# The first block's rows of both MLPs: own buffers, and a norm within the mixer's last tile

## The diff under test

The first block of each MLP gets buffers of its own for its four tiles of rows (`fx`), for the normed rows (`fhm`) and for the squares (`fjunk`), at places that the mixer's end leaves free. `sp_first` loads them from the SyncE program of the mixer's last tiles, and their norm and transposes are placed within the last tile by `FIRST` (MLP 0) or by an earlier `m_norm_time` (MLP 1). The SBUF addresses of the MLP's buffers move, as do its PSUM banks: W1 uses banks 2 to 4, W2 banks 6, 7 and 0, 1, the transposes bank 5, or for the first block one that the mixer's rotation gives. The MLP waits for each buffer's or bank's own last user rather than for the mixer's last residual add. The small state outputs of mixer 0 are stored a tile earlier; the weight slices are issued at other places.

```diff
-        self.hTm = [new("hTm%d" % k, 2048, BF16) for k in range(2)]
-        self.act = new("act", 8192, BF16)
-        self.xn = [new("xn%d" % k, 1024) for k in range(2)]
-        self.xr = [new("xr%d" % k, 1024) for k in range(2)]
-        self.gff = new("gff", 1024)
-        self.gfin = new("gfin", 1024)
-        o = c[0]
-        self.rt = [new("rt%d" % k, 512) for k in range(2)]
-        self.hm = at("hm", o, 512, BF16)
-        self.junkm = at("junkm", o + 512, 512, BF16)
-        assert c[0] <= self.pers0
+        self.hTm = [at("hTm%d" % k, o, 2048, BF16) for k, o in enumerate((33144, 37280))]
+        self.gff = at("gff", 35192, 1024)
+        self.gfin = at("gfin", 36216, 1024)
+        self.act = at("act", 39328, 8192, BF16)
+        self.xn = [at("xn%d" % k, 47520 + 1024 * k, 1024) for k in range(2)]
+        self.xr = [at("xr%d" % k, 49568 + 1024 * k, 1024) for k in range(2)]
+        self.rt = [at("rt%d" % k, 51616 + 512 * k, 512) for k in range(2)]
+        self.hm = at("hm", 51616, 512, BF16)
+        self.junkm = at("junkm", 52128, 512, BF16)
+        assert 52128 + 512 <= self.pers0
+        self.fx = [[at("fx%d_%d" % (l, x), o, 1024) for x, o in enumerate(oo)]
+                   for l, oo in enumerate(((21056, 22080, 24640, 25664), (0, 1024, 2048, 3072)))]
+        self.fhm = [at("fhm%d" % l, o, 512, BF16) for l, o in enumerate((30072, 4096))]
+        self.fjunk = [at("fjunk%d" % l, o, 512, BF16) for l, o in enumerate((30584, 4608))]
...
-TM = (1000.0, 1800.0)
-TO = 1520.0
+TM = (STEP * (NT - 1) + 110.0, STEP * (NT - 1) + 110.0 + 464.0 + 26.0 * 8 + 46.0 + 56.0)
+TO = TM[0] + 464.0 + 56.0
...
+FIRST = {"ssm": (91.0, 96.36, 97.1, 109.71), "rsm": (91.0, 97.0, 99.0, 103.0), "hm": (91.5, 96.62, 97.5, 104.0),
+         "trm": (93.5, 100.62, 101.0, 102.0), "hTm": (96.35, 97.0, 109.70, 109.75)}
+
+
+def m_step_time(bl, bi, x, step, dt):
+
+    if bl[0].l == 0 and bi == 0:
+        return STEP * (NT - 1) + FIRST[step][x]
+    return m_norm_time(bl, bi, x) + dt
+
+
 def m_norm_time(bl, bi, x):
 
     if bi == 0:
-        return bl[0].t0 - 12 + 3.0 * x
+        return bl[0].t0 - 24 + 5.0 * x
     p = bl[bi - 1]
     return p.t0 + p.w1 + 7.5 + x * (p.w2 - 9) / bl[bi].nt
+
+
+def m_banks(u):
+
+    return (6, 7) if u % 2 == 0 else (0, 1)
+
+
+def m_bank_back(q, K, l, banks):
+
+    for b in banks:
+        back = (K.ra if b < 2 else K.rb).back if l == 0 else K.ro.back
+        q.wait_ge(back[b][0], *back[b][1])
...
-            bank = k3 % 3
+            bank = 2 + k3 % 3
             if k3 >= 3:
                 q.wait_ge("relu", l, k3 - 3)
+            else:
+                m_bank_back(q, K, l, (bank,))
...
-            banks = (4, 5) if u % 2 == 0 else (6, 7)
+            banks = m_banks(u)
             for f in range(32):
                 yield b.t0 + b.w1 + b.w2 * (x * 32 + f) / (32 * b.nt)
                 if f == 0 and u >= 2:
                     q.wait_ge("xra", l, u - 2, 1)
+                elif f == 0:
+                    m_bank_back(q, K, l, banks)
...
-    pb16 = K.ps[3][:, :].bitcast(BF16)
     for b in bl:
         for x in range(b.nt):
             u = b.u0 + x
-            yield m_norm_time(bl, b.bi, x)
+            yield m_step_time(bl, b.bi, x, "trm", 0)
             q.wait_ge("hm", l, u)
-            if u > 0:
-                q.wait_ge("hTm", l, u - 1)
+            if b.bi == 0:
+                bank = (K.ra, K.ro)[l].take(q, "trm", (l, u), ("hTm", (l, u)))
+            else:
+                bank = q.S.bank[("trm", l, u)] = 5
+                if u > 4:
+                    q.wait_ge("hTm", l, u - 1)
+                else:
+                    m_bank_back(q, K, l, (5,))
+            pb16 = K.ps[bank][:, :].bitcast(BF16)
+            hm = m.fhm[l] if b.bi == 0 else m.hm
             for k in range(8):
-                ins = e.transpose(pb16[:, k * b.n:(k + 1) * b.n], m.hm[0:b.n, k * 128:(k + 1) * 128], m.identb[0:b.n, 0:b.n])
+                ins = e.transpose(pb16[:, k * b.n:(k + 1) * b.n], hm[0:b.n, k * 128:(k + 1) * 128], m.identb[0:b.n, 0:b.n])
             q.then_inc(ins, "trm", l, u)
...
+            if k3 == 0 and l == 0:
+                q.wait_ge("S", NT - 1, 1)
+                q.wait_ge("o_shift_p")
+            if k3 == 0 and l == 1:
+                q.wait_ge("hb0", NOB - 1)
+                q.wait_ge("ytr", NT - 1)
+                q.wait_ge("o_lru_p")
+                q.wait_ge("o_lru_s")
+            q.then_inc(e.activation(m.rt[k3 % 2][:, 0:b.cols], K.ps[2 + k3 % 3][:, 0:b.cols], AF.Relu), "relu", l, k3)
             k3 += 1
...
-            t = m_norm_time(bl, b.bi, x)
-            yield t - 4
-            q.wait_ge("xn%d" % (u % 2), l, u)
-            m_begin(q, l)
-            if b.bi > 0:
+            yield m_step_time(bl, b.bi, x, "ssm", -4)
+            xn, junk = m.xn[u % 2], m.junkm
+            if b.bi == 0:
+                q.wait_ge("xf%d" % x, l)
+                xn, junk = m.fx[l][x], m.fjunk[l]
+            else:
+                q.wait_ge("xn%d" % (u % 2), l, u)
+                m_begin(q, l)
                 q.wait_ge("act", l, 32 * b.bi - 1)
             if u > 1:
                 q.wait_ge("rsem", l, u - 2)
-            ins = e.activation(m.junkm[0:b.n, :], m.xn[u % 2][0:b.n, :], AF.Square, accum_out=K.smc(SS + u % 2, 1, 0, b.n))
+            elif l == 0:
+                q.wait_ge("h", NT - 1)
+                q.wait_ge("b", NT - 1)
+                q.wait_ge("bo", NT - 1)
+            else:
+                q.wait_ge("ho", NT - 1)
+            ins = e.activation(junk[0:b.n, :], xn[0:b.n, :], AF.Square, accum_out=K.smc(SS + u % 2, 1, 0, b.n))
             q.then_inc(ins, "ssm", l, u)
-            yield t + 1
+            yield m_step_time(bl, b.bi, x, "hTm", 1)
             q.wait_ge("trm", l, u)
             if b.bi > 1:
                 q.wait_ge("w1p", l, 32 * (b.bi - 1) - 1)
             out = m.hTm[b.bi % 2][:, :].rearrange("p (k c) -> p k c", c=512)[:, :, x * 128:x * 128 + b.n]
-            src = K.ps[3][:, :].bitcast(BF16)[:, 0:8 * b.n].rearrange("p (k c) -> p k c", c=b.n)
+            src = K.bk("trm", l, u)[:, :].bitcast(BF16)[:, 0:8 * b.n].rearrange("p (k c) -> p k c", c=b.n)
...
+            elif f == 0 and l == 0:
+                q.wait_ge("ds", NT - 1, 1)
+                q.wait_ge("o6", NT - 1, 1)
+                q.wait_ge("o7", NT - 1, 1)
+            elif f == 0:
+                q.wait_ge("yr", NOB - 1)
+                q.wait_ge("mix", NT - 1)
+                q.wait_ge("ym", NT - 1)
+                q.wait_ge("o_conv_p")
+            if l == 0 and b.bi == 0 and f == 23:
+                q.wait_ge("oy", NT - 1)
...
-    yield TM[l] - 16
-    m_begin(q, l)
-    if l == 0:
-        for nm in ("o_pool_p", "o_shift_p", "o_wkv_p"):
-            q.wait_ge(nm)
-    q.then_inc_dma(e.dma_start(out=m.gff[:, :], in_=dr["ff_g"][l]), "gf", l)
-    if l == 1:
-        for nm in ("o_conv_p", "o_lru_p"):
-            q.wait_ge(nm)
-        q.then_inc_dma(e.dma_start(out=m.gfin[:, :], in_=dr["fin_g"]), "gfn")
-    for b in bl:
+    for b in bl[1:]:
         for x in range(b.nt):
             u = b.u0 + x
             yield max(m_norm_time(bl, b.bi, x) - 7.5, m_norm_time(bl, b.bi, x - 2) - 1.9 if x > 1 else -100.0)
             r, n = tile_rows(u)
             m_stored(q, l, r)
-            if u > 1:
+            if u > 5:
                 q.wait_ge("hm", l, u - 2)
+            else:
+                m_begin(q, l)
+                q.wait_ge("o_wkv_p") if l == 0 else q.wait_ge("o_conv_p")
             q.then_inc_dma(e.dma_start(out=m.xn[u % 2][0:n, :], in_=src[r:r + n, :]), "xn%d" % (u % 2), l, u)
+
+
+def sp_first(q, K, l, tiles):
+
+    m, e, dr = K.m, q.e, K.dr
+    src = (dr["xm1"], dr["xm3"])[l]
+    for x in tiles:
+        m_stored(q, l, 128 * x)
+        if x == 0 and l == 0:
+            q.wait_ge("h", NT - 1)
+        if x == 0 and l == 1:
+            q.wait_ge("pu", NT - 1)
+        if x == 2 and l == 0:
+            q.wait_ge("kp2", NT - 1)
+            q.wait_ge("vt", NT - 1, 1)
+            q.wait_ge("psh")
+        q.then_inc_dma(e.dma_start(out=m.fx[l][x][:, :], in_=src[128 * x:128 * x + 128, :]), "xf%d" % x, l)
+    if 0 not in tiles:
+        return
+    if l == 0:
+        q.wait_ge("py", NT - 1)
+    else:
+        q.wait_ge("zx", NOB - 1, 1)
+        q.wait_ge("mix", NT - 1)
+    q.then_inc_dma(e.dma_start(out=m.gff[:, :], in_=dr["ff_g"][l]), "gf", l)
...
     if i == NOB - 1:
+        yield b.t0 + 18
+        sp_first(q, K, 1, range(4))
...
+    if i == NT - 2:
+        q.wait_ge("ec", NT - 1)
+        q.then_inc_dma(e.dma_start(out=dr["o_pool_p"].rearrange("p (j w) -> p j w", w=15),
+                                   in_=m.EP[:, :].rearrange("p (j w) -> p j w", w=143)[:, :, 0:15]), "o_pool_p")
+        q.wait_ge("psh")
+        q.then_inc_dma(e.dma_start(out=dr["o_shift_p"], in_=m.pc[:, 36:56]), "o_shift_p")
+        sp_first(q, K, 0, (0, 1))
+    if i == NT - 1:
+        sp_first(q, K, 0, (2, 3))
...
-    yield TM[0] - 15
```

(57 more changed lines are left out.)

## The computation

```python
def rmsnorm(x, g):
    xf = x.astype(jnp.float32)
    y = xf * lax.rsqrt(jnp.mean(xf * xf, -1, keepdims=True) + NORM_EPS) * g.astype(jnp.float32)
    return y.astype(x.dtype)
...
    for layer in range(DEPTH):
        ...
            x = x + y @ prm['ev_w_out'][i]      # layer 0: pooling and RWKV-7 mixer; layer 1: gMLP and RG-LRU
        ...
        hf = rmsnorm(x, prm['ff_norm_g'][layer])
        x = x + jnp.square(jax.nn.relu(hf @ prm['ff_w1'][layer])) @ prm['ff_w2'][layer]
    y = rmsnorm(x, prm['final_norm_g'])
```

## The kernel as it stood

| | before |
|---|---|
| device time, median of 3 (us) | 3044.13 |
| lowest and highest (us) | 3026.09, 3286.7 |
| profiled execution (us) | 3030.99 |
| its span, slowest core (us) | 3029.5 |
| spans of all cores (us) | 2996.5 to 3029.5 |
| mean granted TensorE clock of the cores | 0.866 to 0.876 |
| busy in the span: PE, DVE, ACT, POOL (us) | 2414.4, 1154.6, 875.4, 1053.1 |
| L1608, W1 matmuls x2560 (us) | 470.3 |
| L1621, W2 matmuls x2176 (us) | 483.4 |

### Its profile

The page is one execution under the profiler, slowest core; times in us unless marked ns, Lnnn a source line. Parts: engine busy times, 40 slices in busy tenths (PEclk is TensorE's granted clock), DMA queues, the critical chain, the costliest instruction groups (busy, mean ns, idle before and its releaser), DMA issues.

```text
span 3029.5 us, 78474 instructions; the slowest of 8 cores (2996.5 to 3029.5 us)
## 1 busy us (share of the span) xinstructions
PE 2414.4 (80%) x32568; PEld 1663.9 (55%) x32568; DVE 1154.6 (38%) x1715; ACT 875.4 (29%) x1770; POOL 1053.1 (35%) x1253
## 2 busy tenths in 40 slices
PE   1878888888888888878479989981388846998998
PEld 1757777777777777767334444431255523444444
DVE  1355666666666666653201010001266630201111
ACT  1222333333333333232122222201255523222321
POOL 2354444444444444441131324310133213242431
PEclk7778889889899889787689999995688877998999
DMA  9212000000000000040292020177923263101111
GB/s 131 58 74 48 24 24 24 24 24 24 24 24 24 24 24 24 9 79 17 58 176 73 23 82 22 49 153 136 24 81 96 91 134 81 64 24 67 45 50 49
DMA packets 68412, 172.60 MB, mean 57 GB/s; under 512 B 31520, under 2 KB 33184, under 8 KB 62432
## 3 DMA queue, kind: packets, MB, share of 16 engines
q1 hardware_dynamic: 61584, 119.87, 16.8%
q0 software_dynamic: 6480, 47.71, 9.5%
HBM read 176.62 MB, written 38.65 MB: 71 GB/s over the span
## 4 chain that ended last, share of the span: by engine, by line
PE 64%; DVE 10%; issue 10%; DMA 5%; SPq 4%; POOL 2%; ACT 2%; another core or an unknown queue 2%; DVEq 0%; ACTq 0%; POOLq 0%
PE ps L1608 15%; PE ps L1621 14%; PE ps L1037 10%; PE ps L487 5%; DMA xn<-xm 2%; PE ps L1468 2%; PE ps L1198 2%; PE ps L1175 2%; SPq L2307 2%; SPq L2248 1%; DVE G L1115 1%; PE ps L1267 1%; DVE xc L2150 1%; DMA xm<-xro 1%
## 5 line engine op out<-in xcount | busy, mean ns | idle before, releaser
L1621 PE MATMUL ps<-w,act 128*128 128x512 bf16 (+1 forms) x2176 | 483.4, 383 | 0.0
L1608 PE MATMUL ps<-hTm,w 128*128 128x512 bf16 (+1 forms) x2560 | 470.3, 346 | 6.9 <-ACT hTm L1681 2.8
L1733 POOL TENSOR_TENSOR act<-rt 128x512 bf16<-128x512 f32 (+1 forms) x320 | 287.6, 901 | 301.5 <-ACT rt L1655 299.8
L1608 PEld LDWEIGHTS ps<-hTm,w 128*128 128x128 bf16 x2560 | 221.4, 99 | 255.0 <-issue 15.8
L1621 PEld LDWEIGHTS ps<-w,act 128*128 128x128 bf16 (+1 forms) x2176 | 214.8, 100 | 254.3 <-issue 7.8
L1655 ACT ACTIVATE rt<-ps 128x512 f32<-128x512 f32 (+1 forms) x320 | 167.1, 523 | 419.6 <-PE ps L1608 391.7
L1790 DVE SCALAR_TENSOR_TENSOR hm<-xn,sm,gff 128x1024 bf16<-128x1024 f32 (+1 forms) x34 | 43.6, 1282 | 493.9 <-POOL sm L1742 493.8
L1740 POOL TENSOR_SCALAR sm<-sm 128x1 f32<-128x1 f32 (+1 forms) x85 | 18.8, 221 | 528.4 <-ACT junkm L1673 214.2
L1807 DVE TENSOR_TENSOR xr<-ps,xr 128x512 f32<-128x512 f32 (+1 forms) x68 | 43.8, 685 | 405.6 <-PE ps L1621 373.2
L487 PE MATMUL ps<-hT,w_in 128*128 128x128 bf16 (+1 forms) x2992 | 185.6, 223 | 11.4 <-DMA w_in<-w_in_e 7.4
L487 PEld LDWEIGHTS ps<-hT,w_in 128*128 128x128 bf16 x2992 | 171.7, 101 | 22.7 <-issue 17.8
(11 more groups left out here) (274 smaller groups left out, 4898.4 us busy)
## 6 DMA issues: line engine op xcount, KB each, us to landing
w<-ff_w POOLq DMA_DIRECT2D x32, 1024.0 KB, 30.5
xn<-xm SPq DMA_DIRECT2D x32, 512.0 KB, 5.6
xr<-xm SPq DMA_DIRECT2D x32, 512.0 KB, 4.5
xm<-xd SPq DMA_DIRECT2D x33, 256.0 KB, 3.4
xa<-xe SPq DMA_DIRECT2D x16, 512.0 KB, 5.1
xd<-xe SPq DMA_DIRECT2D x16, 512.0 KB, 4.7
xm<-xr SPq DMA_DIRECT2D x16, 512.0 KB, 2.9
xno<-xm SPq DMA_DIRECT2D x16, 512.0 KB, 7.5
```

Source lines behind the costliest of these rows:

```text
L1608: ins = e.matmul(K.ps[bank][:, 0:n], m.W1[l][:, o:o + 128], hT[:, k * 512:k * 512 + n], start=k == 0, stop=k == 7)
L1621: ins = e.matmul(K.ps[banks[hh]][0:b.n, :], m.act[:, f * 512 + x * 128:f * 512 + x * 128 + b.n], m.W2[l][:, f * 1024 + hh * 512:f * 1024 + ...
L1733: q.then_inc(e.tensor_tensor(m.act[:, f * 512:f * 512 + b.cols], rt, rt, ALU.mult), "act", l, k3)
```

## Expected

Both MLPs were taken as bound by TensorE once they run. Removing 45.6 and 42.5 us, less 10 us added, gave 78 us: 2966 us from 3044, 2953 from 3031; a further 10 us pulled down to 2957 us, range 2925 to 3000.

## On the chip

New time over old: 0.989, so faster.

| | before | after |
|---|---|---|
| device time, median of 5 runs each (us) | 3038.59 | 2993.96 |
| lowest (us) | 3026.09 | 2988.29 |
| ratio of the comparable runs | | 0.989 (95% interval 0.9857 to 0.9922) |
| span of the slowest core, profiled execution (us) | 3029.5 | 2986.7 |
| median span of the eight cores (us) | 3021.5 | 2979.2 |

In some executions, whatever the kernel, the cores of one die or of both show a lower granted clock and the time is some per cent longer; the ratios leave these out. The forecast started from 3044.13 us, the median of the first three of the five runs before.

The account below looks back on a forecast made before the run.

Parts of the forecast that it names:

- W1 can start right behind the last projection, or nearly: At both seams, first four tiles normalized inside the mixer's last tile let W1 follow the projection, removing 45.6 and 42.5 us.
- The W2 slices come just when they are needed, 62 us for 11 MB from the end of the projection: First seam: 11 MB at 186 GB/s take 62 us from 1495, against 57.48 us of W1 work; last parts just in time.
- The norms cost 5 us in the mixer's tail: At each seam, added transposes, evictions and norms compete with a latency-bound mixer tail; 5 us taken for each.
- W1 at the second seam no longer waits for the delayed store, perhaps 10 us more: Second seam: W1 needn't wait for the delayed store and the reload behind it; may yield a further 10 us.
- the 4 us of transposes: In the mixer's tail: some 4 us of added transposes, counted with their evictions and norms in 5 us per seam.
- The strongest way to no gain: W1 starts sooner, but weights, stores, bank returns stay; TensorE stalls, norms stretch the tail; about 3040 us; within 2% 0.15.

## Afterwards

### Why the prediction was right in its direction and wrong in its size

Forecast were 2957 us: a sum of 78 us from two seams between mixer and MLP, and part of a further 10 us. The seams were taken as 45.6 us, in which TensorE had nearly nothing to do, and as 42.5 us from the mixer's last residual add to the first W1 matmul; each was to close but for 5 us. Measured were 2993.96 us, near the upper end of the range of 2925 to 3000, a ratio of 0.989, and 42.3 us in the median span.

The main cause of the small gain: the change started W1 sooner, but the norms pulled into the mixer's tail delayed the mixer's own end at both seams, and the weights landed no sooner. At the first seam W1 starts 47.9 us sooner, but the mixer's last projection ends 15.0 us later, the issue of nine weight slices comes 20 us later, and 27.5 us are lost again in the MLP's first block. At the second the norms delay the projection by 23.3 us, and GpSimd waits in the first W1 block for the store of the mixer's last rows, with the MLP's squares behind it, 14.2 us more. Each seam gained 20.4 us.

- *W1 can start right behind the last projection, or nearly.* Right: at the first seam it even started 17.7 us ahead of the end of the projection (core 3), in the gaps of the mixer's tail; at the second 0.9 us behind it. At the second the stretch to close was even longer than forecast: from the end of the projection, and not from the residual add, to W1 it was 58.3 us in the kernel before (core 0).
- *The W2 slices come just when they are needed, 62 us for 11 MB from the end of the projection.* This step failed, and the sum had no term for it. On the slowest core the projection ended at 1504.1 us, and the last slice held TensorE until 1583.8: 80 us. Nine of the eleven slices were issued 15 us after the projection, behind a store that took 13.34 us with two other slices ahead of it, and the transfers of rows share the path. W1 started 18 us ahead of the projection's end, so W2 needed its last slices some 70 us after the W1 start and got them after 97. With those two slices put behind the store GpSimd no longer waited in the block, but the seam took 161.9 us against 160.1, as TensorE's waits in W2 rose from 9.2 to 15.8 us; with 4 MB of W2 left out on top of that it fell to 146.0 us. So bytes and the moment of their issue set the end of this seam. In the kernel before, the DMA path was full until about 109 us after the last state matmul (core 3); after the change the last slice came 116 us behind that matmul. Before, TensorE needed it only later.
- *The norms cost 5 us in the mixer's tail.* This term failed at both seams. At the first, from the last state matmul to the end of the projection it was 35.9 us instead of 20.9, 15.0 us more. At the second, from the last gMLP matmul to the start of the projection it was 35.1 us instead of 11.8, 23.3 us more. An earlier gain row gave back 6.4 us at the second; with the four norms moved behind the tail and batched it was 12.0 us. The term to count there was not the 4 us of transposes but four chains over ScalarE, GpSimd, VectorE and TensorE of 6 to 7 us each, all ahead of the projection. At the first seam no run moved the norms; that they, and the first W1 matmuls behind them, hold the mixer's gate matmuls in TensorE's queue is read from the trace alone.
- *W1 at the second seam no longer waits for the delayed store, perhaps 10 us more.* Wrong: it waited for it through GpSimd, whose next weight slices wait for that store, with the squares behind them. With this issue moved behind 13 squares the W1 part took 55.2 us instead of 69.7 and the seam was 14.2 us shorter.
- *The strongest way to no gain*, stalls within the first block and a longer tail, named what happened; it was given as a case for no gain at all, where it took about half.

Where the 27.5 us at the first seam went can be read from TensorE's timelines (medians of the cores, which need not add up exactly). The W1 part grew by 13.6 us: 6.4 us of waits, 5.7 us of the mixer's last matmuls, which now run inside it, and 2.0 us in which the W1 matmuls themselves took longer. The W2 part grew by 14.4 us: 9.2 us of waits and 4.7 us in which the W2 matmuls took longer (60.0 us against 55.3), as the granted clock fell to 0.52 behind the waits (core 3).

What stays open is what the first seam would gain by two edits that no run made: its norms behind the mixer's projection, as was done at the second, and its W2 slices issued ahead of the store, as their place in SBUF was free some 26 us before their issue (core 3). More loads ahead of that store may slow it down, and the last W1 slice waits for it.

### What to carry to other kernels

When a stage is started earlier, follow each of its inputs on its own path: the gain is that of the input that lands last, and here it was the weights of the second matmul, whose issue stood behind the one slice that had to wait for the mixer's last store. A wait belongs where nothing urgent stands behind it in its engine's queue: the same weight issue cost 14.2 us in one place and nothing 13 squares later. Work that is pulled into the tail of a stage does less harm behind the tail's own chain on every engine it visits, and in batches: four round trips in in-order queues delayed the second seam's projection by 23.3 us, and behind it in a batch they left 4.6 us before W1.

### What the runs showed of the hardware

Short waits of TensorE cost more than their length, since the granted clock falls. In the kernel with two W1 slices moved behind the mixer's store the clock was 1.00 up to 1560 us (core 3) and 0.53 in the ten microseconds behind it, after waits for weights; eight matmuls there took 3.57 us, while in a W1 part without waits 256 matmuls of the same shape took 55.41 us, 1.73 us for eight.

The profile counts a weight slice by what arrives. The weights lie in HBM in float32 and are cast to bfloat16 on the way. The kernel's loads on the first queue are not cast, and its stores are there too; the second queue holds the cast weights. The page of the changed kernel (queue, kind: packets, MB, share) fits this:

```profile
q1 hardware_dynamic: 61584, 119.87, 16.8%
q0 software_dynamic: 6480, 47.71, 9.7%
...
HBM read 176.62 MB, written 38.65 MB: 72 GB/s over the span
```

The first queue without the stores and the second twice are 119.87 - 38.65 + 2 x 47.71 = 176.64 MB, the HBM reads to within 0.02 MB. So the 170 GB/s in the windows in which weights flow almost alone are, as an estimate, 340 GB/s read from HBM, and a full path is not to be read from the GB/s column: it shows 200 where rows in float32 are mixed in. The Trainium skill, "DMA: Bandwidth & Descriptors", section "Specifications", has about 358 GB/s as the HBM limit of one core, half of a stack's 716. The estimate lies 5% under that; no run here has a core reading alone.

A small store is slow behind large loads: the 256 KB stores of the mixer's last rows took 3.8 us (median, core 3) before the change, and 12.0 us (the same) with two weight slices of 1 MB ahead of them. One of 512 KB, with four slices ahead of it, took 17.98 us in the changed kernel and 33.25 us in the kernel before.
